# Half of the retention gate's projection moved between the attention heads of block 2

### What is the reference?

```python
for i in range(DEPTH):
    h = rms_norm(x, norm_mix_g[i])
    proj = h @ w_in[i]
    q_r, k_r, v_r, g_r, q_n, kv_n, gate_n, m_a, m_b = jnp.split(proj, cuts, axis=-1)
    ...
    o_r = retention(qr, kr, vr)
    ...
    y_ret = (jax.nn.silu(g_r) * o_r) @ w_o_ret[i]
    ...
    o_n = nsa(q_n.reshape(B, T, NSA_HEADS, NSA_HD), ...)
    y_nsa = o_n.astype(x.dtype) @ w_o_nsa[i]
    mixed = (jax.nn.sigmoid(m_a) * y_ret + jax.nn.sigmoid(m_b) * y_nsa) @ w_out[i]
    x = x + mixed.astype(x.dtype)
    ...
```

### Which lines change?

The second half of the gate, the unit `ma1`, is taken out of its place behind `ma0`. It comes through the ring after `mb1`, so that it lies in the ring while the pairs run. GpSimd splits it there alone, 16 times a block of 128x256 (eight blocks for each of two halves of the columns): it copies the block rounded and subtracts. TensorE does six products per block, three for each half of the tokens, one group of three before the transposes of a step and one after them, in bank 3; each matmul has 256 columns where one of `ma1` had 512. ScalarE reads the two results out, in the middle of the pairs and after them, and applies the sigmoid after rounding `onsa0`. For this `x_hi` and `x_lo` must live through the pairs, so the heads' outputs get tiles of their own; the rounding of every other one of them moves from VectorE to ScalarE. Scores rotate through banks 4, 5 and 2 where they had two pairs of banks. The product of the gate's second half with `y_ret` moves behind the pairs.

```diff
...
@@ -255,6 +257,11 @@
         with ExitStack() as below:
             below.enter_context(nc.sbuf_tensor("below_hidden", [P, HIDDEN_AT], F32))
             hidden = below.enter_context(nc.sbuf_tensor("hidden", [P, 2, FF_TILES, SEQ], F32R))
+        with ExitStack() as below:
+            below.enter_context(nc.sbuf_tensor("below_heads_parts", [P, PARTS_AT], F32))
+            heads_pair = below.enter_context(nc.sbuf_tensor("heads_pair", [P, KT, 2, SEQ], F32R))
+            fill_w = below.enter_context(nc.sbuf_tensor("fill_w", [P, 2, 2, SEQ], F32R))
+        o_hi, o_lo = heads_pair[:, :, 0, :], heads_pair[:, :, 1, :]
         region = sb("region", [P, REGION])
 
         def at(off, *shape):
...
@@ -498,8 +510,7 @@
                 cols(units, f"{L}vr{j}", w, V_R + j * 512, 512)
             for j in range(4):
                 cols(units, f"{L}gr{j}", w, G_R + j * 512, 512)
-            for j in range(2):
-                cols(units, f"{L}ma{j}", w, M_A + j * 512, 512)
+            cols(units, f"{L}ma0", w, M_A, 512)
             for j in range(4):
                 rows(units, f"{L}oret{j}", I["w_o_ret_2"][i], j * 512, 4)
             def compression(n):
@@ -521,6 +532,7 @@
             unit(units, f"{L}vv", [[(lambda s, j=j, c0=c0, n=n, f=values_half: f(s, j)[:, :, c0:c0 + n], columns(c, n)[:, 4 * j:4 * j + 4, :])
                                     for c0, c, n in ((0, KV_N + 384, P), (P, KV_N + 640, 176))] for j in range(2)])
             cols(units, f"{L}mb1", w, M_B + 512, 512)
+            cols(units, f"{L}ma1", w, M_A + 512, 512)
             for j in range(2):
                 cols(units, f"{L}onsa{j}", I["w_o_nsa_2"][i], j * 512, 512)
             for j in range(2):
...
@@ -703,7 +716,8 @@
                                     v=lambda par, j, vv=vv, g=g: vv[:, j, g, :],
                                     half=m % 2, first=b == 0, last=b == 1, o_key=("NO", i, m // 2),
                                     o_first=m % 2 == 0 and b == 0, o_last=m % 2 == 1 and b == 1, extra=m if b == 0 else None))
-            out[1].s_banks = (6, 7)
+            for n, pair in enumerate(out):
+                pair.s_banks = ((4, 5), (6, 7))[n] if n < EARLY else tuple((4, 5, 2)[(2 * n + par) % 3] for par in range(2))
             return out
 
         block = ctx.enter_context(nc.Block())
@@ -911,13 +925,17 @@
                                    ident[:, :])
                         m.then_inc(full[4 + 2 * t + q], 1)
 
-            def heads(hs, first=0):
+            def heads(hs, first=0, between=None):
                 n = len(hs)
                 for step in range(first, n + 3):
                     if step < n:
                         scores(hs[step])
+                    if between:
+                        between(step, 0)
                     if 0 <= step - 2 < n:
                         turn(hs[step - 2])
+                    if between:
+                        between(step, 1)
                     if step >= 3:
                         values(hs[step - 3])
 
@@ -1352,7 +1370,6 @@
                         turn_retention(a - 1)
                 token_major(f"{L}ma0", x_parts)
                 turn_retention(RET_HEADS - 1)
-                token_major(f"{L}ma1", x_parts)
                 def ready(u):
                     for t in range(TT):
                         B.wait_emptied(pe, ("rT", L, u, t))
@@ -1443,7 +1460,31 @@
                     B.wait_emptied(pe, ("pcT", L, t))
                 for t in range(TT):
                     B.wait_emptied(pe, (f"{L}vv", "t", t))
-                heads(nsa_heads(i), first=EARLY)
+
+                def fill(step, t):
+
+                    q = step - EARLY - (step > EARLY + KT)
+                    if q >= FILL_STEPS or step == EARLY + KT:
+                        return
+                    n, k = q // KT, q % KT
+                    if t == 0:
+                        if k == 0:
+                            B.take(pe, ("fill", L, n), FILL_BANK)
+                        pe.wait_ge(fill_ready, i * FILL_STEPS + q + 1)
+                    w = fill_w[:, q % 2]
+                    acc = bank[FILL_BANK][:, t * SEQ:(t + 1) * SEQ]
+                    hi, lo = x_hi[:, k, t * P:(t + 1) * P], x_lo[:, k, t * P:(t + 1) * P]
+                    start = k == 0 and t == 0
+                    mm(acc, hi, w[:, 0, :], start=start, stop=False)
+                    mm(acc, lo, w[:, 0, :], start=False, stop=False)
+                    m = mm(acc, hi, w[:, 1, :], start=False, stop=k == KT - 1 and t == 1)
+                    if t == 1:
+                        if k == KT - 1:
+                            m.then_inc(full[FILL_BANK], 1)
+                        else:
+                            m.then_inc(fill_started, 1)
+
+                heads(nsa_heads(i), first=EARLY, between=fill)
 
                 def turn_mix(n):
 
@@ -1456,8 +1497,8 @@
                             m = tr(bank[b][:, t * P:(t + 1) * P], xs[:, t, k * P:(k + 1) * P], ident[:, :])
                         m.then_inc(full[b], 1)
 
-                token_major(f"{L}onsa0", x_parts, made=lambda k: ("NO", i, k // 2))
-                token_major(f"{L}onsa1", x_parts, after=lambda: turn_mix(0))
+                token_major(f"{L}onsa0", (o_hi, o_lo), made=lambda k: ("NO", i, k // 2))
+                token_major(f"{L}onsa1", (o_hi, o_lo), after=lambda: turn_mix(0))
                 token_major(f"{L}out0", x_parts, second_half=lambda: turn_mix(1), made=lambda k: ("mixT2", L, k))
                 token_major(f"{L}out1", x_parts, after=lambda: turn_h(ffn_key, 0))
                 ffn(L, g_hi, g_lo)
@@ -1475,6 +1516,8 @@
 
                 if name in SPLIT:
                     sp.wait_ge(w_lo_ready, first_piece[name] + last_piece_of(name, j) + 1)
+                elif name in FILL:
+                    sp.wait_ge(fill_ready, (FILL[name] + 1) * FILL_STEPS)
                 else:
                     sp.wait_ge(unit_read, whole_number[name] + 1)
 
@@ -1555,6 +1598,23 @@
                         pool.wait_ge(w_hi_ready, first_piece[name] + (p + 1))
                         src, view = piece_of(name, index[name] % RING, p)
                         tt(view(w_lo), src, view(w_hi), ALU.subtract).then_inc(w_lo_ready, 1)
+
+            def fill_weights(name):
+
+                s, i = wait_landed(pool, name), FILL[name]
+                src = ring[:, s, :].rearrange("p (k n) -> p k n", k=KT)
+                for q in range(FILL_STEPS):
+                    n, k = q // KT, q % KT
+                    if q >= 2:
+                        used = q - 1
+                        if used % KT == 0:
+                            B.wait_full(pool, ("fill", i + 2, used // KT - 1))
+                        else:
+                            pool.wait_ge(fill_started, i * (FILL_STEPS - 2) + used - used // KT)
+                    w, v = fill_w[:, q % 2], src[:, k, n * SEQ:(n + 1) * SEQ]
+                    nc.gpsimd.tensor_copy(w[:, 0, :], v)
+                    pool.drain()
+                    tt(w[:, 1, :], v, w[:, 0, :], ALU.subtract).then_inc(fill_ready, 1)
 
             remainders("eq")
             reciprocal_rms("0m")
@@ -1635,8 +1695,10 @@
                     tt(mv[:, r:r + 1, 1], mv[:, r:r + 1, 1], half[:, 0:1], ALU.pow).then_inc(gn_rstd, 1)
                     if r % 2:
                         remainders(following, first=HELD)
-                remainders(f"{L}ma1", f"{L}oret0", f"{L}oret1", f"{L}oret2", f"{L}oret3", f"{L}kk")
-                remainders(f"{L}qn0", f"{L}qn1", f"{L}mb0", f"{L}vv", f"{L}mb1", f"{L}onsa0", f"{L}onsa1", f"{L}out0", f"{L}out1")
+                remainders(f"{L}oret0", f"{L}oret1", f"{L}oret2", f"{L}oret3", f"{L}kk")
+                remainders(f"{L}qn0", f"{L}qn1", f"{L}mb0", f"{L}vv", f"{L}mb1")
+                fill_weights(f"{L}ma1")
+                remainders(f"{L}onsa0", f"{L}onsa1", f"{L}out0", f"{L}out1")
                 ffn(L)
             pool.wait_ge(gain_loads, 32)
             for t in range(TT):
@@ -1703,13 +1765,15 @@
                 high(key, (4, 5, 6, 7))
                 round_weights(name, 5)
 
-            def heads(hs, first=0):
+            def heads(hs, first=0, between=None):
                 n = len(hs)
-                for step in range(n + 2):
+                for step in range(n + 4 if between else n + 2):
                     if first <= step - 1 < n:
                         exps(hs[step - 1])
-                    if step >= 2:
+                    if 0 <= step - 2 < n:
                         probabilities(hs[step - 2])
+                    if between:
+                        between(step)
 
             def exps(pair):
                 for par in range(2):
...
@@ -2086,8 +2147,31 @@
                     evacuate(("pcT", L, t), n_pcT[:, :, t * P:(t + 1) * P])
                 for t in range(TT):
                     evacuate((f"{L}mb1", "t", t), xs[:, t, 512:D], func=ACT.Copy, scale=rstd[:, t:t + 1])
-                heads(nsa_heads(i), first=EARLY)
```

(65 more changed lines are left out.)

### What does the profiler show before the change?

The page is one execution under the profiler, slowest core; times in us unless marked ns, Lnnn a source line. Parts: engine busy times, 40 slices in busy tenths (PEclk is TensorE's granted clock), DMA queues, the critical chain, the costliest instruction groups (busy, mean ns, idle before and its releaser), DMA issues.

```text
span 2061.8 us, 32417 instructions
## 1 busy us (share of the span) xinstructions
PE 2014.0 (98%) x12407; PEld 1755.8 (85%) x12407; DVE 870.2 (42%) x2029; ACT 1088.3 (53%) x2124; POOL 1624.4 (79%) x1293
## 2 busy tenths in 40 slices
PE   9999999999999999999999989999999999999998
PEld 8798999897889899898778858888997788678886
DVE  5512565065532466173323272563332412644551
ACT  4454665455244566445454585544444554865444
POOL 6595898976386798999799608899997897268998
PEclk9999999989999999999999999999999999999999
DMA  9753555543054476565446605555554466235553
GB/s 306 140 189 118 184 184 185 183 159 103 1 173 155 153 237 215 169 199 190 137 167 191 220 22 164 184 184 187 181 188 159 143 196 224 78 110 177 190 201 109
DMA packets 244271, 343.14 MB, mean 166 GB/s; under 512 B 8819, under 2 KB 172755, under 8 KB 243989
## 3 DMA queue, kind: packets, MB, share of 16 engines
q1 hardware_dynamic: 231832, 330.83, 48.7%
q10 hardware_dynamic: 12285, 10.24, 2.5%
HBM read 336.85 MB, written 4.19 MB: 165 GB/s over the span
## 4 chain that ended last, share of the span: by engine, by line
PE 84%; POOL 6%; DVE 3%; issue 3%; ACT 2%; POOLq 1%; DMA 1%; DVEq 0%; SPq 0%; ACTq 0%
PE bank L774 9%; PE bank L781 9%; PE bank L777 9%; PE bank L796 7%; PE bank L824 7%; PE bank L830 7%; PE bank L827 6%; POOL w_lo L1557 5%; PE bank L854 5%; PE bank L857 5%; PE bank L861 5%; PE bank L801 4%; DVE E L2271 1%; DVE E L2285 1%; PE bank L742 1%
## 5 line engine op out<-in xcount | busy, mean ns | idle before, releaser
L1557 POOL TENSOR_TENSOR w_lo<-ring,w_hi 128x512 fp32r<-128x512 f32 (+1 forms) x1216 | 1577.5, 1317 | 387.4 <-ACT w_hi L1652 351.3
L1652 ACT ACTIVATE w_hi<-ring 128x512 fp32r<-128x512 f32 (+1 forms) x1216 | 757.5, 630 | 789.2 <-PE bank L824 265.2
L774 PE MATMUL bank<-x_pair,w_hi 128*128 128x256 f32 x1504 | 380.8, 285 | 2.2 <-DVE x_pair L2171 1.5
L777 PE MATMUL bank<-x_pair,w_hi 128*128 128x256 f32 x1504 | 378.3, 284 | 0.0
L824 PE MATMUL bank<-w_hi,x_pair 128*128 128x512 f32 (+1 forms) x752 | 299.1, 398 | 2.6 <-issue 1.6
L774 PEld LDWEIGHTS bank<-x_pair,w_hi 128*128 128x128 f32 x1504 | 289.5, 192 | 5.0 <-issue 1.5
L827 PE MATMUL bank<-w_hi,x_pair 128*128 128x512 f32 (+1 forms) x752 | 292.8, 390 | 0.0
L777 PEld LDWEIGHTS bank<-x_pair,w_hi 128*128 128x128 f32 x1504 | 289.6, 193 | 0.4
L781 PE MATMUL bank<-x_pair,w_lo 128*128 128x256 f32 x1504 | 242.2, 283 | 0.0
L830 PE MATMUL bank<-w_lo,x_pair 128*128 128x512 f32 (+1 forms) x752 | 234.3, 393 | 3.4 <-POOL w_lo L1557 2.6
L781 PEld LDWEIGHTS bank<-x_pair,w_lo 128*128 128x128 f32 x1504 | 208.1, 193 | 0.0
(11 more groups left out here) (328 smaller groups left out, 2444.5 us busy)
## 6 DMA issues: line engine op xcount, KB each, us to landing
ring<-in_w_in SPq DMA_DIRECT2D x74, 1024.0 KB, 5.0
ring<-in_ffn_w_up SPq DMA_DIRECT2D x44, 1024.0 KB, 5.1
ring<-in_w_ffn_in SPq DMA_DIRECT2D x44, 1024.0 KB, 5.1
ring<-in_ffn_w_down SPq DMA_DIRECT2D x20, 1024.0 KB, 4.9
ring<-in_w_ffn_out SPq DMA_DIRECT2D x20, 1024.0 KB, 4.9
ring<-in_xattn_wkv SPq DMA_DIRECT2D x16, 1024.0 KB, 5.3
ring<-in_w_o_ret SPq DMA_DIRECT2D x16, 1024.0 KB, 4.9
ring<-in_od_w_in SPq DMA_DIRECT2D x12, 1024.0 KB, 5.2
```

What stands on the lines that cost most here:

```text
L774: m = mm(out_, view(w_hi)[:, k, :], x_hi[:, 4 * kh + k, :], start=start, stop=False)
L777: mm(out_, view(w_hi)[:, k, :], x_lo[:, 4 * kh + k, :], start=False, stop=False)
L1557: tt(view(w_lo), src, view(w_hi), ALU.subtract).then_inc(w_lo_ready, 1)
L1652: return A(o, i_, ACT.Copy, **kw)
```

### What were the times without the change?

| what | value |
|---|---|
| time, median of three | 2060.83 us |
| the profiled execution's own time | 2063.64 us |
| its span in the trace | 2061.8 us |
| TensorE busy | 2014.0 us, 98% |
| GpSimd busy | 1624.4 us, 79% |
| ScalarE busy | 1088.3 us, 53% |
| VectorE busy | 870.2 us, 42% |
| TensorE on the chain that ended last | 84% |
| GpSimd on that chain | 6% |

### What happened to the run time?

The edit hardly moved the run time (+0.30%).

The changed kernel takes 2066.89 us (median of seven runs, 2064.53 to 2070.23), where the kernel before takes 2060.83 us (seven runs, 2057.86 to 2063.44). The ratio is 1.0030, with a 95% interval of 1.0019 to 1.0041: slower by some 6 us. Measured again later beside other runs it was 1.0032 (1.0019 to 1.0046). The profiled execution took 2064.53 us, its span is 2062.6 us. It is the shortest of the seven, and the profiled one of the kernel before, 2063.64 us, is longer than that kernel's median, so the two traces together show far less than the whole loss.

A forecast was written before the change was run, and what follows sets the result against it. TensorE was taken to bound both places: 10.8 us removed less 7.5 us added gains 3.3 us a layer, 6.6 for two; with 1 us charged in layer 3, net about 5.5 us, so 2055.5 us, range 2048 to 2063.

The forecast's parts named there:

- forecast of 5.5 us less: Whole kernel: net gain of about 5.5 us, from 6.6 us over two layers less 1 us charged in layer 3.
- The removal of `ma1`: Old place of the gate's second half: taking it out removes 10.8 us of TensorE's path per layer.
- The 96 matmuls: In the pairs: 96 added matmuls of 256 columns at 0.12 us each, 11.5 us of TensorE time.
- Some 4 us of them: In the pairs: some 4 of the 5.9 us that TensorE idles are filled; the rest, at start and drain, remains.
- 7.5 were forecast: The pairs take 11.5 - 4 = 7.5 us longer per layer.
- the sum charged 16: Both layers' added time: pairs 7.5 us longer in each, plus 1 us at the end of layer 3's pairs.
- a mean step of the pairs before: Pairs before the change: 2.46 us from scores to scores, every other step 0.60 us more, on average 2.76.
- The step with the fill: Pairs after the change: a step becomes about 3.5 us, set by TensorE alone.
- ScalarE's last read of the gate: End of the pairs, before `onsa0` is rounded: mostly hidden in layer 2's 1.61 us wait, 1 us charged in layer 3.
- "keep up": In the pairs: GpSimd's splitting has 3 us a step and should keep pace.
- "stay below 3 us a step": In the pairs with the fill: VectorE and ScalarE each need less than 3 us a step.
- its rival: Pairs: three-bank rotation and GpSimd's copies delay VectorE, no idle time fills, 0.25 us a step; about 2070 us; slower 0.18.

### Why was the prediction wrong?

**The main cause.** The change took 6.1 us more (2066.89 against 2060.83 us, ratio 1.0030), above the upper end of the forecast range, 2063 us, and two things that the prediction did not charge made up the difference to its forecast of 5.5 us less. The larger: the product of the gate's second half with `y_ret` was moved behind the pairs of attention heads. There it stands on VectorE just in front of the mixing, the sum whose transposes TensorE needs next, and TensorE waits for VectorE, 2.21 us in layer 2 and 2.23 in layer 3. With that product moved into an idle stretch of VectorE some 9 us earlier, and nothing else changed, the kernel took 2059.63 us, 7.3 us less. The smaller: while the pairs run, GpSimd's splitting slows VectorE's scaling of the probabilities, for which TensorE then waits. With that splitting left out as well (GpSimd splits only two blocks of a layer, and TensorE multiplies these again and again), the kernel took 2055.45 us, 4.2 us less again and 0.28% (0.19 to 0.38%) below the kernel before.

**What was right.** The removal of `ma1`, the gate's second half, from its old place was reckoned at 10.8 us per layer; the traces show 10.87 and 10.85. The 96 matmuls that now run between the pairs (the fill) were reckoned at 0.12 us each, 11.5 us per layer, and TensorE's busy time from the first scores to the output projection went from 41.70 to 54.35 us in layer 2, 12.65. Some 4 us of them were to fall into TensorE's idle time, which fell from 7.2 to 2.6 us, by 4.65. So this stretch grew by 8.0 us where 7.5 were forecast. With both uncharged costs gone (the second by leaving GpSimd's work out), the trace shows the two layers 6.7 and 8.6 us longer over the pairs and up to the mixing, 15.3 where the sum charged 16, and the gain measured is 6.0 us, near the forecast 5.5. The sum stood on sound terms and left two out. One of its readings was off, without harm: a mean step of the pairs before was put at 2.76 us, taking every other step as 0.60 us longer than 2.46; in the trace these others take 3.20 to 3.97 us, as TensorE also waits for VectorE in them, and the mean is 3.0. The step with the fill, put at 3.5 us, came out at 3.47 in layer 2.

**The step that failed first: a consumer that moved along.** The prediction's sum counted matmuls, and charged 1 us for ScalarE's last read of the gate. The product of the gate with `y_ret`, which the diff moves too, is nowhere in it. The program gives VectorE its work in this order, so the two instructions of the product take 3.05 us in front of the mixing. In the kernel before, the mixing of the second half starts as soon as the attention's output projection is done, after 0.61 us in which VectorE is idle. Little covers the product, so TensorE's transposes of the second half come 2.26 us later in each layer. With the gate's projection back in its old place, the rest of the change kept and only this product put late, the time went from 2060.53 to 2063.71 us, or 3.5 us by the ratios (0.9999 to 1.0016), and the trace shows a wait at the same place, 1.81 us in each layer.

**The clock took a part.** Over the timed runs the mean granted clock of TensorE was 0.9907 with the change, 0.9920 before it and 0.9918 with the product moved. By estimate, 0.0013 of 2065 us is 2.7 us, so nearly half of the 6.1. The traces show two places. Over the 5.6 us behind the wait the granted clock was 0.70, that is partly 1.2 instead of 2.4 GHz, in one of the two layers in each of two traces of the changed kernel, and the stretch there took 1.6 us longer (16.13 against 14.54 us). With GpSimd's splitting left out and the product still late, it was 0.70 in both layers; with the product moved, 1.00 in both. Behind the 1.81 us waits of the kernel with the gate's projection in its old place no such stretch followed. The other place is the start of the pairs in layer 3, 0.67 over 5.16 us, in the trace with the product moved too. Not all of this is extra: the kernel before has its own stretch of lower clock in each of these layers, ahead of the pairs (0.96 over 48.7 us, 0.95 us lost), which the first trace of the changed kernel does not have. Why the clock fell in one layer and not in the other is not settled.

**The product was long and, by the rows, because GpSimd worked beside it.** All durations of the same kind of product on 128x512 numbers, both inputs in SBUF, in the kernel before and in the changed one (minimum, median and maximum in ns):

```profile
L2762 DVE TENSOR_TENSOR region<-region,E x8: 628/1779/1781, 1112.2 to 1699.9; 128x512 f32<-128x512 f32 x8
```

```profile
L2937 DVE TENSOR_TENSOR region<-region x4: 1349/1570/1777, 1256.6 to 1843.0; 128x512 f32<-128x512 f32 x4
```

The 628 ns belong to the one instruction of each layer that starts before GpSimd's next subtraction does; those that start while one runs take 1.35 to 1.78 us. The mixing itself, where one input is in a bank, takes 0.64 us each (1.28 for two) beside the same subtractions. No run took the subtractions away from the product, so that they are the cause is read from these rows. At 0.63 us each the products would have taken 1.26 instead of 3.05 us, 1.79 less, and the wait, by an estimate from these rows, 0.4 us instead of 2.21. The Trainium skill, SBUF — State Buffer, section "Who interferes with whom", says that a VectorE instruction with two SBUF inputs contends with a GpSimd instruction that reads SBUF, and one with at most one SBUF input, outside certain modes, does not; the trace agrees, 1.78 against 0.63 us for the first and 0.64 us for the second.

**The second step that failed: the splitting at no price.** The prediction has GpSimd's splitting "keep up" with 3 us a step and VectorE "stay below 3 us a step", and charges neither; that GpSimd delays VectorE is only in its rival. GpSimd kept up: TensorE never waited longer for a block than the 0.33 us that it also takes where the profile names no releaser. But it has a cost in another place. VectorE's 64 scalings over the pairs of a layer went from 16.2 to 24.1 us, as they ran beside GpSimd's copies and subtractions, and fell back to 16.1 with the splitting left out. Two steps in the changed kernel, timeline:

```profile
1207.13 1.01 DVE L2369 TENSOR_SCALAR E<-E,coef 128x128 f32<-128x128 f32 x4
...
1209.58 0.40 POOL L1615 CAST fill_w<-ring 128x256 fp32r<-128x256 f32 x1 [4.79 <-PE bank L1480]
...
1210.08 1.49 DVE L2369 TENSOR_SCALAR E<-E,coef 128x128 f32<-128x128 f32 x4
1210.12 0.83 POOL L1617 TENSOR_TENSOR fill_w<-ring,fill_w 128x256 fp32r<-128x256 f32 x1
```

Alone the four scalings take 1.01 us, beside GpSimd 1.49. Most of it is hidden while TensorE sets the pace, but four times in layer 2 TensorE's transposes waited, 1.8 us together. The stretch with the pairs shrank by 1.7 and 2.7 us when the splitting was left out. In layer 3 half of that is the clock: the lower clock at the start of the pairs, 1.4 us, stands in the three traces with the splitting and in neither of the two without it. Whether the splitting causes it is not shown.

**The rival was half right.** The prediction's way to the slower side was that the rotation of three banks and GpSimd's copies delay VectorE, at about 2070 us. The banks are out: with them, the own tiles and ScalarE's rounding but the gate in its old place, the kernel took 2060.53 us, ratio 0.9999 (0.9990 to 1.0008). With the fill but without the splitting the stretch with the pairs grew no more than the sum charged (15.3 against 16 us), so the three banks do not hold the fill up either. GpSimd's part is real, 4.2 us, but smaller than that rival needed.

**What stays open.** The two traces of the changed kernel show 2.0 and 4.8 us of the loss in the two layers; both are of executions faster than the median, and the trace before is of one slower than its median. The lists of the granted clock account for 2.7 us of the 6.1, by estimate, but where in a median execution the clock falls, and why, stays open.

### What carries over to other kernels?

When work moves to a later place, list the instructions that use its result and see on which engine each now stands, and in front of what; a product of 3 us with an idle stretch of almost 7 us nearby cost 7 us because it stood behind that stretch instead of in it. GpSimd's spare time was not free here, as its work lengthened VectorE's on operands in SBUF: take the price of an operation from a row where the same neighbours are at work, 1.78 us here and not 0.63. On a path where TensorE never waits, even a wait of 2 us should be looked for in the trace, with the granted clock behind it.

### What did the runs show of the hardware that was not expected?

A VectorE product of two SBUF tensors of 128x512 took 628 ns when it started ahead of GpSimd's subtraction and up to 1781 ns beside GpSimd's subtractions, and once 3.84 us (in the kernel with the late product and without the splitting, beside four of GpSimd's subtractions for the output projection). VectorE's scalings, with one tensor in SBUF as input and output and one number per partition, also suffer: 316 ns in the mean without GpSimd, 436 with it. GpSimd loses too: a subtraction of 128x512 that it started beside such a product took 1.75 us, where 1.31 us is the median of the five around it. And a wait of TensorE of 2.2 us was followed by a stretch of lower clock in one layer of two, in a different layer from one execution to the next, and behind waits of 4.7 and 2.2 us in both layers where the splitting was left out; two waits of 1.81 us were followed by none. With that stretch a wait of 2.2 us took 3.9 us in its place (2.27 + 1.6), without it 2.3.
